# Expert items of unequal size: rank-sized capacities, packed half passes and four weight slots

### Which function is being tuned?

```python
D_MODEL, N_EXPERTS, TOP_K, D_FF_E = 1024, 8, 2, 1408

def swiglu(u, w1, w3, w2):
    return (jax.nn.silu(u @ w1) * (u @ w3)) @ w2

def moe_swiglu(u, router_w, router_b, w1, w3, w2):
    bsz, s_len, d = u.shape
    t = u.reshape(-1, d)
    logits = (t @ router_w).astype(jnp.float32) + router_b.astype(jnp.float32)
    top_v, top_i = lax.top_k(logits, TOP_K)
    probs = jax.nn.softmax(top_v, axis=-1)
    gate = jnp.einsum('tk,tke->te', probs, jax.nn.one_hot(top_i, N_EXPERTS, dtype=jnp.float32)).astype(u.dtype)
    out = jnp.zeros_like(t)
    for e in range(N_EXPERTS):
        out = out + gate[:, e:e + 1] * swiglu(t, w1[e], w3[e], w2[e])
    return out.reshape(bsz, s_len, d)
```

### What does the change do?

The kernel now ranks the experts other than the first by their number of rows. The first expert's item keeps 128 rows. The three largest of the others take 192 rows in one item (a heavy item: 128 as before and 64 packed), the next one 128, and the three smallest 64 (a light item, packed alone). Rows beyond these capacities get extra items of 128. A packed pass puts the upper parts of 64 rows and their remainders side by side into one 128-column stationary operand, so that two matmuls take the place of three, and the two halves of the result are added afterwards by ScalarE and VectorE. Items 0 to 5 are written out, items from 6 on run in a loop, and the last is a light item. The weight ring has four slots where it had six. Shown is the core of the diff; the helpers' semaphores and tables are left out.

```diff
-MRING = 6
+MRING = 4
 MOE_TILES = 12
 PAIRS = 3
-ITEMS = 13
-OVER = ITEMS - NE
+OVER = 5
+ITEMS = NE + OVER
+LAST = ITEMS - 1
+HALF = P // 2
+
+
+Item = namedtuple("Item", "it m q h")
+ITEM = (Item(0, 0, None, None), Item(1, 1, 0, 0), Item(2, None, 1, None), Item(3, 2, 2, 1), Item(4, None, 3, None),
+        Item(5, 3, 4, 2))
+LOOPED = len(ITEM)
+RANKS = (0, 6, 1, 5, 2, 3, -1, -1, -1, -1, -1, 4)
+ADDED = (0, 1, 4, 7)
+PADDED = (2, 3, 5, 6, 8)
+
+
...
+            def load_item(it, at, ahead=0):
+
+                e = sp.value_load(lists[0:1, at:at + 1] if isinstance(at, int) else lists[0:1, ds(at, 1)],
+                                  min_val=0, max_val=NE - 1)
                 for s in range(MOE_TILES):
-                    sp.wait_ge(S("split_lo"), it * MOE_TILES + (s - MRING + 1))
-                    load_expert(it, s)
+                    sp.wait_ge(S("split_lo"), it * MOE_TILES + (ahead * MOE_TILES + s - MRING + 1))
+                    load_expert(e, s)
 
...
+            for x in ITEM[1:]:
+                load_item(x.it, x.it)
+            n_last = sp.value_load(lists[0:1, ITEMS:ITEMS + 1], min_val=LOOPED + 1, max_val=LAST)
+            with sp.Fori(LOOPED, n_last) as it:
+                load_item(it, it)
+            before_last = sp.value_load(lists[0:1, ITEMS + 1:ITEMS + 2], min_val=LOOPED, max_val=LAST - 1)
+            load_item(before_last, LAST, 1)
...
+            def scatter(m):
+
+                gp.wait_ge(S("ye_ready"), m * 2 + 4)
+                gp.wait_ge(S("rows_out_ready"), m * 2 + 2)
+                gp.wait_ge(S("y_added"), added(m) * 16 + 16)
                 gp.sem_inc(S("pool_turn"), 1)
                 gp.indirect_dma_start(y_dram, bass.IndirectOffsetOnAxis(ap=rows_out[:, :], axis=0), ye, None,
                                       compute_op=ALU.add).then_inc(S("y_added"), 16)
 
+            def packed_scatter(q):
+
+                gp.wait_ge(*since("ye2_ready", q * 2 + 2))
+                gp.wait_ge(*since("packed_out_ready", q * 2 + 2))
+                gp.wait_ge(S("y_added"), PADDED[q] * 16 + 16)
+                gp.sem_inc(S("pool_turn"), 1)
+                gp.indirect_dma_start(y_dram, bass.IndirectOffsetOnAxis(ap=rows_out2[0:HALF, :], axis=0), ye2, None,
+                                      compute_op=ALU.add).then_inc(S("y_added"), 16)
+
+            def item(x):
+
+                if next_main(x):
+                    gather(next_main(x)[0])
+                if next_packed(x):
+                    packed_gather(next_packed(x)[0])
+                if x.m is not None:
+                    scatter(x.m)
+                if x.q is not None:
+                    packed_scatter(x.q)
+
...
+            def lower(x, f, n):
+
+                packed_done(x, 2 * f + n)
+                if x.h is not None and f:
+                    act.wait_ge(*since("ph_ready", x.q * 4 + f))
+                elif f >= 2:
+                    act.wait_ge(*since("ph_ready", x.q * 4 + f - 1))
+                nc.scalar.activation(folded(x, f)[:, n, :], ps[HALF:P, pbank(x, f, n), 0:FE // 4], ACT.Copy) \
+                    .then_inc(S("lower_ready"), 1)
+
+            def packed_silu(x, f):
+                act.wait_ge(*since("folded", x.q * 4 + f + 1))
+                nc.scalar.activation(folded(x, f)[:, 0, :], folded(x, f)[:, 0, :], ACT.Silu) \
+                    .then_inc(S("psilu_ready"), 1)
+
...
+            def packed_kept(q):
+
+                if q:
+                    v.wait_ge(S("y_added"), PADDED[q - 1] * 16 + 32)
+                v.wait_ge(*since("xrow2_in", q * 16 + 16))
+                v.wait_ge(*since("packed_in_ready", q + 1))
+                V.tensor_copy(rows_out2[:, :], rows_in2[:, :]).then_inc(S("packed_out_ready"), 1)
+                V.tensor_copy(gslot2[:, 1:2], gslot2[:, 0:1]).then_inc(S("packed_out_ready"), 1)
+
...
+            def upper(x, f):
+
+                t = folded(x, f)[:, 0, :]
+                v.wait_ge(*since("lower_ready", x.q * 8 + 2 * f + 1))
+                V.tensor_tensor(t, ps[0:HALF, pbank(x, f, 0), 0:FE // 4], t, ALU.add).then_inc(S("folded"), 1)
+
+            def packed_hidden(x, f):
+
+                t = folded(x, f)
+                v.wait_ge(*since("lower_ready", x.q * 8 + 2 * f + 2))
+                step(V.tensor_tensor(t[:, 1, :], ps[0:HALF, pbank(x, f, 1), 0:FE // 4], t[:, 1, :], ALU.add))
+                v.wait_ge(*since("psilu_ready", x.q * 4 + f + 1))
+                V.tensor_tensor(he2[:, f * (FE // 4):(f + 1) * (FE // 4)], t[:, 0, :], t[:, 1, :], ALU.mult) \
+                    .then_inc(S("ph_ready"), 1)
+
...
+            def next_rows(x):
+                if x.m is not None:
+                    rows_kept(x.m)
+                if x.q is not None:
+                    packed_kept(x.q)
+                if next_main(x):
+                    if x.m is not None:
+                        v.wait_ge(S("rows_out_ready"), x.m * 2 + 2)
+                    if next_packed(x):
+                        v.wait_ge(*since("found2_mm", next_packed(x)[0] + 1))
+                    slot_rows(*next_main(x))
+                if next_packed(x):
+                    if x.q is not None:
+                        v.wait_ge(*since("packed_out_ready", x.q * 2 + 2))
+                    packed_rows(*next_packed(x)[:2])
+
...
+            def light_item(x, last):
+                it = x.it
+                next_places(x)
+                for f in range(4):
+                    upper(x, f)
+                    split(it, 2 * f + 3)
+                    packed_hidden(x, f)
+                    if f < 3:
+                        split(it, 2 * f + 4)
+                    if f == 0:
+                        next_rows(x)
+                for n in range(2):
+                    packed_lo(x, n)
+                if last:
+                    for c in range(C):
+                        step(V.tensor_scalar(rowc[:, c:c + 1], rowf2, con("dummy")[:, 0:1], float(-P * c),
+                                             ALU.add, ALU.add))
+                        V.tensor_scalar(hotrow[:, c * P:(c + 1) * P], con("iota"), rowc[:, c:c + 1], None,
+                                        ALU.is_equal).then_inc(S("hot_ready"), 1)
+                split(it, 10)
+                split(it, 11)
                 if not last:
-                    expert_in_lo(it + 1)
-                    split(it, MOE_TILES)
-                    split(it, MOE_TILES + 1)
-                    split(it, MOE_TILES + 2)
-
+                    packed_out(x, 0)
+                    inputs(x)
+                    split(it, 12)
+                    split(it, 13)
+                    packed_out(x, 1)
+                    split(it, 14)
+
...
+            def up_packed(x, s):
+
+                f, n = s // 2, s % 2
+                if s == 0:
+                    pe.wait_ge(*since("xp_lo", x.q + 1))
+                if f >= 2:
+                    pe.wait_ge(*since("ph_ready", x.q * 4 + f - 1))
+                for k in range(KB):
+                    w = slice(k * W, (k + 1) * W)
+                    M.matmul(ps[:, pbank(x, f, n), 0:W], xp[:, k, :], whi[s % PAIRS][:, w], start=k == 0, stop=False)
+                    e = M.matmul(ps[:, pbank(x, f, n), 0:W], xp[:, k, :], wlo[s % PAIRS][:, w],
+                                 start=False, stop=k == KB - 1)
+                e.then_inc(S("w_used" if x.m is None else "p_mm"), 1)
+
...
+            def turn_packed(x):
+                pe.wait_ge(*since("ph_ready", x.q * 4 + 4))
+                for n in range(2):
+                    for f in range(8 * n, min(8 * n + 8, FEB)):
+                        e = M.transpose(ps[:, 5 + n, (f % 8) * HALF:(f % 8 + 1) * HALF], he2[:, f * P:(f + 1) * P],
+                                        ident[0:HALF, 0:HALF])
+                    e.then_inc(S("phT_mm"), 1)
+
+            def split_done(x, s):
+                pe.wait_ge(S("split_lo"), x.it * MOE_TILES + (s + 1))
+
...
+            def heavy_item(x):
+
+                for s in range(8):
+                    split_done(x, s)
+                    if s == 3:
+                        found_read(x)
+                    up_packed(x, s)
+                    up_main(x, s)
+                    if s == 1:
+                        outputs_read(x)
+                        next_found(x)
+                turn_packed(x)
+                turn_h(x, 0, 2)
+                turn_h(x, 1, 3)
+                turn_h(x, 2, 4)
+                for n in range(4):
+                    split_done(x, 8 + n)
+                    down_packed(x, n)
+                    down_main(x, n)
+                    if n == 1:
+                        inputs(x)
+
...
+    put("rkrow", np.broadcast_to(np.float32(RANKS), (P, ITEMS - 1)))
+    put("caprow", np.broadcast_to(P + HALF + HALF * (e == 0).astype(np.float32), (P, NE)))
```

More of the change, by code:

```diff
@@ L41, with looped, closing, next_main @@
 RING = 4
-MRING = 6
+MRING = 4
 MOE_TILES = 12
 PAIRS = 3
-ITEMS = 13
-OVER = ITEMS - NE
+OVER = 5
[9 more added lines that the diff above has]
```

(290 more changed lines are left out.)

522 lines of the change are left out of this document (309 added, 213 removed).

### What does the profiler show before the change?

One profiled execution on the slowest core, in us unless ns is written; L12 is line 12 of the kernel. 1 busy time (PEld: TensorE's weight loads), 2 busy tenths in 40 slices (PEclk: granted clock), 3 DMA queues, 4 the chain that ended last, 5 costly groups with the idle time before them and its releaser, 6 DMA issues. The chain is left out here.

```text
span 1580.9 us, 23838 instructions
## 1 busy us (share of the span) xinstructions
PE 1492.9 (94%) x8783; PEld 1351.7 (86%) x8783; DVE 1262.0 (80%) x1669; ACT 800.2 (51%) x1069; POOL 330.9 (21%) x408
## 2 busy tenths in 40 slices
PE   5999999799999998999999997999999999999996
PEld 1768876599999997997776895999999999999995
DVE  6868788678887986886787845988888888888885
ACT  1222223543233227445677625676776776767763
POOL 2201003700000103002998053010011000110103
PEclk9999999899999999999999898999999999999998
DMA  9534434365566533333221035899999999999861
GB/s 380 191 113 172 134 123 150 99 220 218 214 242 247 216 120 107 107 107 124 103 81 67 1 143 220 314 369 344 367 359 384 348 362 366 379 351 346 366 254 40
DMA packets 50440, 349.69 MB, mean 221 GB/s; under 512 B 6049, under 2 KB 6449, under 8 KB 22721
## 3 DMA queue, kind: packets, MB, share of 16 engines
q1 hardware_dynamic: 31680, 278.88, 45.8%
q0 software_dynamic: 18256, 68.30, 12.9%
q10 hardware_dynamic: 432, 1.57, 0.2%
HBM read 335.22 MB, written 13.50 MB: 221 GB/s over the span
## 5 line engine op out<-in xcount | busy, mean ns | idle before, releaser
L2028 DVE TENSOR_TENSOR arena_r<-arena,arena_r 128x2816 fp32r<-128x2816 f32 x132 | 405.9, 3090 | 47.4 <-ACT arena_r L1130 46.2
L2909 PE MATMUL ps<-arena_r,uT_r 128*128 128x352 f32 (+1 forms) x1188 | 365.8, 308 | 0.0
L1130 ACT ACTIVATE arena_r<-arena 128x2816 fp32r<-128x2816 f32 x132 | 337.5, 2557 | 49.9 <-PE ps L2909 49.9
L2909 PE MATMUL ps<-arena_r,zT_r 128*128 128x352 f32 x1408 | 345.2, 326 | 1.1 <-DVE arena_r L2028 1.1
L2545 PE MATMUL ps<-sqT_r,arena_r 128*128 128x384 f32 x963 | 258.2, 340 | 7.6 <-DVE uT_r L1677 7.6
L2909 PEld LDWEIGHTS ps<-arena_r,zT_r 128*128 128x128 f32 x1408 | 245.5, 188 | 1.9 <-DVE arena_r L2028 1.6
L2909 PEld LDWEIGHTS ps<-arena_r,uT_r 128*128 128x128 f32 x1188 | 223.5, 188 | 0.0
L2545 PEld LDWEIGHTS ps<-sqT_r,arena_r 128*128 128x128 f32 x963 | 177.2, 190 | 8.2 <-issue 8.1
L2909 PE MATMUL ps<-arena_r,spare_r 128*128 128x256 f32 x968 | 176.5, 284 | 4.2 <-DVE arena_r L2028 4.2
L2545 PE MATMUL ps<-arena_r,arena_r 128*128 128x384 f32 x848 | 159.8, 342 | 3.3 <-DVE zT L1688 2.0
L2909 PEld LDWEIGHTS ps<-arena_r,spare_r 128*128 128x128 f32 x968 | 149.0, 189 | 6.7 <-DVE arena_r L2028 6.5
(11 more groups left out here) (469 smaller groups left out, 2467.1 us busy)
## 6 DMA issues: line engine op xcount, KB each, us to landing
arena<-in_w_moe SPq DMA_DIRECT2D x132, 1408.0 KB, 7.5
arena<-in_w_up SPq DMA_DIRECT2D x22, 1024.0 KB, 4.9
zT<-in_w_adav POOLq DMA_DIRECT2D x32, 512.0 KB, 4.5
arena<-in_w_xbc SPq DMA_DIRECT2D x12, 1024.0 KB, 4.8
arena<-in_w_down SPq DMA_DIRECT2D x8, 1408.0 KB, 6.2
spare<-in_w_adav POOLq DMA_DIRECT2D x20, 512.0 KB, 5.0
sqT<-in_w_adav POOLq DMA_DIRECT2D x16, 512.0 KB, 3.8
arena<-in_w_z SPq DMA_DIRECT2D x8, 1024.0 KB, 4.8
```

What stands on the lines that cost most here:

```text
L1130: nc.scalar.activation(whi[s % PAIRS], slot(s % MRING), ACT.Copy) \
L2028: V.tensor_tensor(wlo[s % PAIRS], slot(s % MRING), whi[s % PAIRS].bitcast(F32), ALU.subtract) \
L2909: m = M.matmul(out, a, b, start=first and n == 0, stop=last and n == 2)
```

### What were the times without the change?

| quantity | value |
|---|---|
| device time, median of three runs | 1586.89 us (1585.82 to 1588.72) |
| profiled execution, span from first to last instruction | 1580.9 us |
| TensorE busy, share of the span | 1492.9 us, 94% |
| VectorE busy, share of the span | 1262.0 us, 80% |
| HBM read | 335.22 MB |
| 1300 to 1350 us, in the expert stage: TensorE, VectorE, ScalarE busy | 49.48, 43.04, 35.06 us of 50 |
| the same stretch: granted clock, DMA share, rate | 1.00, 0.93, 363 GB/s |

### What did the forecast say?

TensorE was taken to set the pace, except in light items, bound by VectorE. Eight items summed to 534 us for 557 us before, about 23 us less: 1563 us, range 1530 to 1605.

### Did it help?

The edit saved 0.98% of the run time.

The kernel became a little faster: 1572.4 us (median of four runs, 1569.22 to 1573.0) for 1586.36 us before. The two medians stand as 0.991 to 1; the ratio estimated from the single runs is 0.9902, with a 95% interval of 0.9886 to 0.9919. Forecast were 1563 us and a gain of 23 us; the gain is 14 us. The capacities fit: eight items run. The profiled execution took 1571.83 us, its span 1570.1 us.

A forecast was written before the change was run, and what follows sets the result against it.

The forecast's parts named there:

- the count of matmuls: Packed passes: an up tile has 16 matmuls for 24, a down tile 22 for 33, together 32 us a pass.
- Three plain items at 50.6 us each: Expert stage: eight items remain of 11, which removes three full items, 3 x 50.6 = 152 us.
- The rival that was priced: Expert stage: one expert exceeds its capacity, a ninth item of about 51 us runs, about 1614 us; slower had chance 0.18.
- Heavy items: Three items of the expert stage: about 82 us of matmuls plus some 4 us of unhidden transposes, 86 us each.
- the unhidden part: Heavy items: some 4 us in which no up tile hides the transposes.
- Light items: Bound by VectorE: 37 us of splits and about 11 us of other work, 48; 10 us more waiting after heavy items.
- the sum: Expert stage after the change: 51 + 3 x 86 + 2 x 58 + 59 + 50 = 534 us, for 557 us before.
- The first item: First expert's plain item: 51 us in the sum after the change, 50.6 us an item before.
- Plain and last item: End of the expert stage: 59 us for the plain item after a heavy one, 50 us for the last light item.

### Why was the prediction right in direction, with too large a gain?

**The main cause.** The change saves three items of 50.65 us, 152 us, and spends nearly all of it again: about 96 us on packed matmuls in the three heavy items, which TensorE paces, some 25 us by which the two inner light items outlast plain ones, which it doesn't pace, and some 16 us in the first, the last plain and the closing item. By the count of matmuls, some 32 us, a light item would have been a gain of 19 us over a plain one; instead the two inner ones took 61.3 and 64.6 us, because VectorE must split all twelve tiles of an expert however few rows it has, and stood 6.4 and 10.1 us for two scatters that follow one another. With these two items run as plain ones of 128 rows, which is more matmul work but has no wait for the second scatter, the kernel took 1554.2 us for 1572.4 us. With only the place of the wait moved, four splits later, it took 1559.7 us, and the two items 54.7 and 56.5 us; with half of VectorE's remainders left out of the light items besides, 1545.4 us, and the items about 50 us.

**What was saved.** Three plain items at 50.6 us each was right: 132 weight tiles became 96, so every expert is fetched once. The rival that was priced, a ninth item, did not come.

**Heavy items.** Forecast were 86 us for each: 82 us of matmuls and 4 us of transposes that nothing hides. Measured were 82 to 84 us. The first heavy item has 81.3 us of TensorE time in 82.0. The packed pass therefore costs about what the counts of matmuls say, 31 to 33 us, and the unhidden part was sized too high.

**Light items.** Forecast were 58 us for each inner one: 48 us of VectorE work and 10 us of waiting for the scatters. The mechanism was right and is shown by the run in which the wait was moved behind the next splits: it vanished, and the pairs of light and heavy item became 6.4 and 8.0 us shorter. The sizes were too low by 3 and 7 us. VectorE's work is 45 us, not 48; the wait was 6.4 and 10.1 us; and another 9 us, which the sum had not, are short waits of VectorE for ScalarE's half of the split and around the transposes (7.4 and 1.8 us in the first of them). The Trainium skill ("DMA: Bandwidth & Descriptors", Rules for kernel authors) says that an accumulating DMA beside another access of the same bytes can lose an addition and must wait for the earlier one; no run here shows a lost addition, and in this kernel the chain of scatters is simply in the program.

**The first item.** The sum held 51 us for it on both sides, so no change. It became 7.7 us longer (55.1 us for 47.3 from its third split on). In it VectorE runs the ranking of the experts and the lists between the splits, some 7 us of small operations of 0.15 to 0.5 us each, where there were some 4 us before (and another 2 us ahead of the third split). VectorE is busy 48.7 us from that split on for 43.5 before, and TensorE stands 6.7 us for 1.6. That this addition is the cause was read from the trace alone and not tried.

**Plain and last item.** The plain item after a heavy one took 54.6 us (forecast 59, with 10 us of waiting for the scatters; VectorE's wait there was 4.6 us). The last item and the tail took 83.9 us for 79.7 before, where the sum had no loss. In the last light item weights arrived 9.6 to 11.5 us after their issue, for a median of 6.9 us in the whole kernel, and ScalarE waited 6.7 us for them; whether four slots or the reads of the result beside them are the cause was not tried.

**The sum.** Heavy and plain items came out some 14 us below the forecast, the two light items some 10 us, the first item 8 us and the last item with the tail 5 us above it, so that the forecast gain of 23 us and the measured one of 14 us lie close together partly because these errors have opposite signs, which is luck. Between the third split of the first item and the end, the profiled executions differ by 15.5 us; before that, in code that is nearly all the same, by 4.7 us the other way. The median gain of 14 us includes whatever of that is lasting.

**What it was not.** The shorter ring did not take the gain: the kernel before with four slots in place of six took 1587.5 us for 1587.2 us, and in the two inner light items of the changed kernel ScalarE never waited for weights.

### What carries over to other kernels?

Work that is cut for one engine is worth its time only as far as the others can follow: a smaller batch of rows still fetches and splits every weight, so a light item here still took 54.7 us with 45 us of VectorE work and no wait for the scatters, and about 50 us with a quarter of that work gone, whatever TensorE saved. Before packing such an item, sum each engine's work for that item alone, not for the average of the stage.

An in-order engine that reads the bookkeeping of the next item early stands there when that depends on a DMA; the same read placed four splits later met no wait in the two items, and that was worth 12.7 us here.

### What did the hardware show beyond that?

TensorE's granted clock fell in the light items; in the first one it was at 0.50 after waits of 1.9, 8.7 and 5.6 us. Two stretches of it (from and to, length, then busy us and count of TensorE, weight loads, VectorE, ScalarE and GpSimd, the granted clock, DMA share, GB/s) show the two levels: 1.00 (2.4 GHz) while TensorE ran without a break, and 0.50 (1.2 GHz) after it had waited 1.9 us, from 1143.4 us on, and run twelve small matmuls.

```profile
1140.00:1143.00 3.00, 3.00 (x20) 3.00 (x20) 1.56 (x1) 2.98 (x3) 1.37 (x1) 1.00 1.01 387
1147.00:1149.00 2.00, 2.00 (x8) 2.00 (x8) 2.00 (x1) 2.00 (x1) 1.28 (x1) 0.50 0.99 389
```

The matmuls then started 0.29 us apart where 0.16 us is usual, and busy time rose with it. In the first light item TensorE was busy at the lower level for some 13 us of its 42; at the upper level that work would take about half as long, so the item's work is some 35 us, an estimate from these figures (some 32 us by count of packed matmuls, the rest transposes and lookups). Here busy time thus overstates the work of an engine that waits. The Trainium skill ("TensorE: Matmul & The Clock Gate", Part 1) describes a gate that passes half of the pulses or all of them, by how busy TensorE was; the trace agrees, with stretches at 0.50 and at 1.00. What the lower clock cost at the end is not separated here from the waits that caused it.
